# Last block of a transformer layer: x scaled one step behind its norm, projection quarters interleaved with norms, early feed-forward products in the banks of the residual sums

**Trace summary.** The page is one execution under the profiler, slowest core; times in us unless marked ns, Lnnn a source line. Parts: engine busy times, 40 slices in busy tenths (PEclk is TensorE's granted clock), DMA queues, the critical chain, the costliest instruction groups (busy, mean ns, idle before and its releaser), DMA issues. The chain is left out here.

```text
span 2823.9 us, 44247 instructions; the slowest of 8 cores (2811.3 to 2823.9 us)
## 1 busy us (share of the span) xinstructions
PE 2516.5 (89%) x14880; PEld 1241.1 (44%) x14880; DVE 1406.8 (50%) x2469; ACT 1120.3 (40%) x1673; POOL 568.4 (20%) x1556
## 2 busy tenths in 40 slices
PE   3786599999999989679999889868999999999998
PEld 1343244344443434346666654434444444444443
DVE  4322146568676679545546753424443344334335
ACT  1423277667676732144448851122111211211122
POOL 1546675534434312100000000000000000000000
PEclk8898799999999989799999999989999999999999
DMA  9999656656554334530227644224755454646523
GB/s 214 139 176 207 123 126 131 115 101 104 108 96 87 59 53 70 115 75 1 31 75 166 158 124 87 31 30 67 93 80 80 70 81 69 89 65 84 76 45 134
DMA packets 191931, 270.82 MB, mean 96 GB/s; under 512 B 54112, under 2 KB 153696, under 8 KB 185056
## 3 DMA queue, kind: packets, MB, share of 16 engines
q0 software_dynamic: 86096, 145.07, 35.7%
q1 hardware_dynamic: 105616, 122.92, 16.7%
HBM read 374.69 MB, written 38.34 MB: 146 GB/s over the span
## 5 line engine op out<-in xcount | busy, mean ns | idle before, releaser
L1692 DVE TENSOR_TENSOR x<-pw,x 128x512 f32<-128x512 f32 x544 | 373.9, 691 | 609.2 <-PE pw L1765 508.4
L1079 PE MATMUL pm<-wk,QdT 128*128 128x512 bf16 x2048 | 483.5, 385 | 1.2 <-ACT regM L920 1.2
L1821 PE MATMUL pq<-OT,regM 128*128 128x512 bf16 x2048 | 448.5, 381 | 7.4 <-ACT regM L1665 5.2
L1765 PE MATMUL pw<-regM,QdT 128*128 128x512 bf16 x2048 | 444.5, 379 | 0.0
L1012 DVE TENSOR_SCALAR_CACHE_REDUCE OT<-OT,bis 128x2048 uint8<-128x2048 f32 (+3 forms) x216 | 391.2, 1811 | 22.7 <-DVE bis L1024 1.2
L1261 ACT ACTIVATE P<-pS 128x1024 bf16<-128x1024 f32 (+7 forms) x352 | 284.9, 830 | 171.5 <-PE pS L1401 147.3
L1671 ACT ACTIVATE pq<-pq 128x512 f32<-128x512 f32 x128 | 74.5, 582 | 684.0 <-PE pq L1821 684.0
L1821 PEld LDWEIGHTS pq<-OT,regM 128*128 128x128 bf16 x2048 | 200.9, 98 | 251.3 <-issue 13.2
L1765 PEld LDWEIGHTS pw<-regM,QdT 128*128 128x128 bf16 x2048 | 200.1, 98 | 241.9
L943 ACT ACTIVATE regM<-pz 128x1024 bf16<-128x1024 f32 x288 | 279.9, 1028 | 63.6 <-PE pz L1107 62.9
L1079 PEld LDWEIGHTS pm<-wk,QdT 128*128 128x128 bf16 x2048 | 200.2, 99 | 232.3 <-issue 13.5
(11 more groups left out here) (232 smaller groups left out, 2759.3 us busy)
## 6 DMA issues: line engine op xcount, KB each, us to landing
m<-x_all SPq DMA_DIRECT2D x64, 512.0 KB, 5.1
QdT<-xT POOLq DMA_DIRECT2D x64, 512.0 KB, 6.3
regM<-w_up POOLq DMA_DIRECT2D x16, 2048.0 KB, 22.7
regM<-w_down POOLq DMA_DIRECT2D x16, 2048.0 KB, 16.2
Vd_scr<-regM SPq DMA_DIRECT2D x16, 516.0 KB, 10.8
V<-Vd_scr SPq DMA_DIRECT2D x8, 1032.0 KB, 8.4
wk<-xq SPq DMA_DIRECT2D x8, 1024.0 KB, 26.7
wk<-wk_side POOLq DMA_DIRECT2D x2, 4096.0 KB, 58.7
```

The lines of the kernel that those rows point to most:

```text
L1079: op = pe.matmul(pm[u % 2][:], lhsT=xB[t % 2][:, c, :], rhs=wk[:, c, 384 + 512 * i:896 + 512 * i], start=c == 0, stop=c == 15)
L1692: dve.tensor_tensor(out=xs_, in0=pw[k % 4][:], in1=xs_, op=ALU.add).then_inc(added.up(), 1)
L1765: op = pe.matmul(o_, lhsT=aT[ch % 2][:, fb, qs], rhs=wd[ch % 2][:, fb, g * 512:(g + 1) * 512], start=4 * i + fb == 0, stop=4 * i + fb == n ...
L1821: op = pe.matmul(pq[:, b * 512:b * 512 + 512], lhsT=wu[ch % 2][:, c, fb * 128:(fb + 1) * 128], rhs=hT[:, c, half * 512:half * 512 + 512], ...
```

**Starting point.**

| | us |
|---|---|
| three runs, median (lowest to highest) | 2835.49 (2826.40 to 2836.07) |
| the profiled execution, its time | 2826.61 |
| its span (slowest core of 2811.3 to 2823.9) | 2823.9 |
| TensorE busy in the span | 2516.5 (89%) |
| VectorE, ScalarE, GpSimd busy | 1406.8, 1120.3, 568.4 |

**Reference program.**

```python
x = x + jnp.concatenate([a, bb], axis=-1) @ w_out[l]
hc = rmsnorm(x, g_cross[l])
mem_n = rmsnorm(mem, g_mem[l])
x = x + memory_cross_attention(hc, mem_n, w_q_cross[l], w_k_cross[l], w_v_cross[l], w_o_cross[l])
hm = rmsnorm(x, g_mlp[l])
x = x + jnp.square(jax.nn.relu(hm @ w_up[l])) @ w_down[l]
...
return rmsnorm(x, g_final)
```

**Modification.** The scaling of x leaves step N and becomes a step X of its own, which stands later in the list. The quarters of W of tiles 4 to 7 and their norms stand between the attention products of the first half. SC follows a W or U product where it preceded it. Two of the Q products of the second half stand between the last transposes. The first eight U products (chunks 0 and 1, first half) take their turn in the four banks pw, with W, WO and D; TensorE then waits for the bank's earlier owner, which ScalarE frees if it was a U and VectorE otherwise. The second load of up weights is issued at WO(1, 0) in place of Q(1, 0).

```diff
--- before.py
+++ after.py
@@ -1502,19 +1502,21 @@
             def SC(half, h):
                 return [("S", half, h)]
 
-            order = W(0) + W(1) + N(0, 0) + W(2) + T(0, 0) + N(0, 1) + W(3) + T(0, 1) + N(0, 2)
-            order += W(4, 0) + W(5, 0) + T(0, 2) + N(0, 3) + W(6, 0) + W(7, 0) + T(0, 3) + Q(0)
+            def X(k, s):
+                return [("X", k, s)]
+
+            order = W(0) + W(1) + N(0, 0) + X(0, 0) + W(2) + T(0, 0) + N(0, 1) + X(0, 1) + W(3) + T(0, 1) + N(0, 2) + X(0, 2)
+            order += W(4, 0) + N(0, 3) + W(5, 0) + T(0, 2) + X(0, 3) + W(6, 0) + T(0, 3) + W(7, 0) + Q(0)
             for h in range(4):
-                order += SC(0, h) + W(4 + h, 1)
-            for s in range(4):
-                order += PV(s) + W(4 + s, 2) + TO(s)
-            order += WO(0) + W(4, 3) + N(1, 0) + N(0, 4) + WO(1) + W(5, 3) + T(1, 0) + T(0, 4) + N(1, 1) + N(0, 5)
-            order += WO(2) + W(6, 3) + T(1, 1) + T(0, 5) + N(1, 2) + N(0, 6) + WO(3) + W(7, 3) + T(1, 2) + T(0, 6) + N(1, 3) + N(0, 7)
-            order += T(1, 3) + T(0, 7) + Q(1)
+                order += W(4 + h, 1) + SC(0, h)
+            order += W(4, 2) + PV(0) + W(4, 3) + N(0, 4) + TO(0) + W(5, 2) + X(0, 4) + PV(1) + W(5, 3) + N(0, 5) + TO(1) + T(0, 4)
+            order += W(6, 2) + X(0, 5) + PV(2) + W(6, 3) + N(0, 6) + TO(2) + T(0, 5) + W(7, 2) + X(0, 6) + PV(3) + W(7, 3) + N(0, 7) + TO(3) + T(0, 6)
+            order += WO(0) + X(0, 7) + N(1, 0) + WO(1) + T(0, 7) + X(1, 0) + N(1, 1) + WO(2) + T(1, 0) + X(1, 1) + N(1, 2) + WO(3) + T(1, 1) + X(1, 2) + N(1, 3)
+            order += Q(1)[0:1] + T(1, 2) + X(1, 3) + Q(1)[1:2] + T(1, 3) + Q(1)[2:4]
             for h in range(4):
-                order += SC(1, h) + U(0, 0, h)
-            order += U(1, 0, 0) + PV(4) + U(1, 0, 1) + TO(4) + PV(5) + WO(4) + TO(5) + PV(6) + N(1, 4) + WO(5) + TO(6) + PV(7)
-            order += T(1, 4) + N(1, 5) + WO(6) + TO(7) + N(1, 6) + T(1, 5) + WO(7) + U(1, 0, 2) + T(1, 6) + N(1, 7) + U(1, 0, 3) + T(1, 7)
+                order += U(0, 0, h) + SC(1, h)
+            order += U(1, 0, 0) + PV(4) + U(1, 0, 1) + TO(4) + PV(5) + WO(4) + TO(5) + N(1, 4) + PV(6) + WO(5) + X(1, 4) + N(1, 5) + TO(6) + T(1, 4) + PV(7)
+            order += WO(6) + X(1, 5) + N(1, 6) + TO(7) + T(1, 5) + WO(7) + X(1, 6) + N(1, 7) + T(1, 6) + U(1, 0, 2) + X(1, 7) + T(1, 7) + U(1, 0, 3)
             order += U(0, 1) + U(1, 1)
             for ch in range(NCH - 2):
                 order += [("D", (ch,), s, g) for s in range(NQ) for g in range(4)] + U(ch + 2, 0) + U(ch + 2, 1)
@@ -1524,6 +1526,9 @@
 
             wturn, tturn, qturn = {}, {}, {}
             qbefore, qowner = {}, [0, 0]
+            early = [("U", ch, 0, fb) for ch in range(2) for fb in range(4)]
+            ring = [step for step in order if step[0] in ("W", "WO", "D") or step in early]
+            place = {step: k for k, step in enumerate(ring)}
             nq = nt = nw = 0
             for step in order:
                 if step[0] in ("W", "WO", "D"):
@@ -1535,6 +1540,9 @@
                 elif step[0] == "TO":
                     tturn[step] = nt
                     nt += 1
+                elif step in early:
+                    qturn[step] = (nq, None)
+                    nq += 1
                 elif step[0] in ("Q", "U"):
                     b = nq % 2
                     qturn[step], qbefore[step] = (nq, b), qowner[b]
@@ -1544,6 +1552,10 @@
                     qturn[step], qbefore[step] = (nq, 0), max(qowner)
                     nq += 1
                     qowner = [nq, nq]
+
+            def bank(step):
+
+                return pw[place[step] % 4][:] if step in place else pq[:, qturn[step][1] * 512:qturn[step][1] * 512 + 512]
 
             def wdone(*step):
 
@@ -1607,7 +1619,7 @@
                         elif step == ("WO", 0, 0):
                             w.wait_ge(w_full, wdone("W", 7, 2))
                             up(0)
-                        elif step == ("Q", 1, 0):
+                        elif step == ("WO", 1, 0):
                             w.wait_ge(w_full, wdone("W", 7, 3))
                             up(1)
                         elif step == ("U", 1, 0, 2):
@@ -1665,8 +1677,8 @@
                             act.activation(out=(PA, PB)[half][:, h, :, :].rearrange("p m q -> p (m q)"), in_=pq[:], func=AF.Exp, scale=128.0 ** -0.5).then_inc(q_ev.up(), 1)
                         elif kind == "U":
                             ch, half, fb = step[1:]
-                            k, b = qturn[step]
-                            p_ = pq[:, b * 512:b * 512 + 512]
+                            k = qturn[step][0]
+                            p_ = bank(step)
                             w.wait_ge(q_full, k + 1)
                             act.activation(out=p_, in_=p_, func=AF.Relu).then_inc(q_mid.up(), 1)
                             if ch < 2:
@@ -1689,22 +1701,25 @@
                                 w.wait_ge(x_in[s], 16)
                             w.wait_ge(w_full, k + 1)
                             xs_ = x1[:, s, g * 512:(g + 1) * 512]
-                            dve.tensor_tensor(out=xs_, in0=pw[k % 4][:], in1=xs_, op=ALU.add).then_inc(added.up(), 1)
+                            dve.tensor_tensor(out=xs_, in0=bank(step), in1=xs_, op=ALU.add).then_inc(added.up(), 1)
                         elif kind == "N":
                             k, s = step[1:]
                             j = nturn[step]
                             w.wait_ge(x_sq, j + 1)
                             dve.tensor_scalar(out=stx[:, k, s, 1:2], in0=stx[:, k, s, 0:1], scalar1=1.0 / D, scalar2=EPS, op0=ALU.mult,
                                               op1=ALU.add).then_inc(x_var.up(), 1)
-                            w.wait_ge(x_rs, j + 1)
-                            if k < 2:
-                                dve.tensor_scalar(out=xb[nb[step] % 2][:], in0=x1[:, s, :], scalar1=stx[:, k, s, 2:3], scalar2=None, op0=ALU.mult).then_inc(x_bf.up(), 1)
-                            else:
+                            if k == 2:
+                                w.wait_ge(x_rs, j + 1)
                                 w.wait_ge(f_in, 16)
                                 if s >= 2:
                                     w.wait_ge(st_y[s % 2], 16 * (s // 2))
                                 dve.scalar_tensor_tensor(out=y[s % 2], in0=x1[:, s, :], scalar=stx[:, k, s, 2:3], in1=gf, op0=ALU.mult,
                                                          op1=ALU.mult).then_inc(y_done.up(), 1)
+                        elif kind == "X":
+                            k, s = step[1:]
+                            j = nb["N", k, s]
+                            w.wait_ge(x_rs, j + 1)
+                            dve.tensor_scalar(out=xb[j % 2][:], in0=x1[:, s, :], scalar1=stx[:, k, s, 2:3], scalar2=None, op0=ALU.mult).then_inc(x_bf.up(), 1)
                         elif kind == "T":
                             k, s = step[1:]
                             u = tturn[step]
@@ -1739,15 +1754,22 @@
                 @block.tensor
                 def _(pe):
                     w = Once(pe)
+
+                    def free(w, before):
+                        if before[0] == "U":
+                            w.wait_ge(q_ev, qturn[before][0] + 1)
+                        else:
+                            w.wait_ge(added, wturn[before] + 1)
+
                     for step in order:
                         kind = step[0]
                         if kind in ("W", "WO", "D"):
                             s, g = step[-2:]
                             k = wturn[step]
                             qs = slice(s * 128, (s + 1) * 128)
-                            if k >= 4:
-                                w.wait_ge(added, k - 3)
-                            o_ = pw[k % 4][:]
+                            if place[step] >= 4:
+                                free(w, ring[place[step] - 4])
+                            o_ = bank(step)
                             if kind == "W":
                                 for c in range(16):
                                     op = pe.matmul(o_, lhsT=OT[:, c, qs], rhs=wo[:, g, c, :], start=c == 0, stop=c == 15)
@@ -1813,12 +1835,14 @@
                             op.then_inc(q_full.up(), 1)
                         elif kind == "U":
                             ch, half, fb = step[1:]
-                            k, b = qturn[step]
-                            w.wait_ge(q_ev, qbefore[step])
+                            if step in place:
+                                free(w, ring[place[step] - 4])
+                            else:
+                                w.wait_ge(q_ev, qbefore[step])
                             w.wait_ge(u_in[ch % 2], 16 * (ch // 2 + 1))
                             w.wait_ge(t_ev, tturn["T", 1, 4 * half + 3] + 2)
                             for c in range(16):
```

(2 more changed lines are left out.)

**Predicted.** TensorE was taken to set the end, with gains only ahead of 1954 us. The terms 22 + 9 + 3 + 3 = 37 us, less 2 for new waits, gave 35 us: 2800 us, range 2785 to 2817.

**Effect.** New time over old: 0.9911, so faster.

| | before | changed |
|---|---|---|
| median of 5 runs, us | 2836.07 | 2808.16 |
| ratio of the times, with its 95% interval | | 0.9911 (0.9890 to 0.9932) |
| profiled execution, its time and span, us | 2826.61, 2823.9 | 2798.50, 2797.0 |
| TensorE busy in the span, us | 2516.5 | 2488.0 |

The kernel became 0.9% faster, about 25 us.

The account below looks back on a forecast made before the run.

Parts of the forecast that it names:

- The ceiling: Ahead of 1954 us: 46 us of TensorE idle and 13 us of slower matmuls, about 59 us at most.
- The crowded stretch: 1804 to 1863 us, last W quarters, eight norms and transposes: 37 us instead of 59, a gain of 22 us.
- the score stretch: 1880 to 1911 us: four more banks let softmax and evictions hide under products, 9 of 9.8 us idle gained.
- the tail: The stretch to 1954 us, nearly bound by VectorE: of 9.1 us idle only 3 us gained.
- 3 around the first queries and attention products: The remaining 6 us of idle time, around the first queries and attention products, give 3 us.
- The rival of the forecast: 16 transposes each wait another 1287 ns of VectorE, shared banks delay, 21 us more: 2856 us; chance of slower 0.02.

**Why the prediction was right in sign and size, and where its sum was off.**

The forecast was 2800 us (2785 to 2817), 35 us under before. The kernel took 2808.16 us, about 25 us under it (0.9911, 0.9890 to 0.9932). The ceiling was read rightly: TensorE sets the end, its waits and slow clock ahead of the feed-forward part were all there was to win, and the part behind took 841.4 us in both kernels. Below, the block is the time from the first W product to the first D product, and all its times are of one core's profile. It fell from 309.2 to 281.2 us, by 28.0. By stretches the forecast was 7 us too high in the crowded one, 4 too low in the score stretch and 6 too high in the tail. That the total came so near is in part luck, since one miss took back some of the others.

**Main cause.** TensorE waited less for VectorE and for ScalarE. Up to the end of the second Q set it had waited 8.8 us for VectorE's additions and 10.2 us for its evictions of transposes, and behind that 10.5 us for ScalarE to free the two banks shared by Q, SC and U; in the changed kernel all of these are gone. Two parts of the change did it. The first is the new order: the scaling of x stands apart from its norm, so that VectorE's additions and evictions don't stand behind GpSimd's power and the scaling, and the work is interleaved. With the banks changed alone the block took 300.8 us, so the new order took off the other 19.6. It needs the later scaling: with only that taken back the block took 301.3 us, and the kernel was no longer measurably faster than before (ratio 0.9985, 0.9962 to 1.0007). The second is the banks of eight early products: changed alone they took 8.4 us off the block, and with only that taken back it took 292.4 us, 11.2 more.

**The crowded stretch (forecast 22 us, and 3 around the first queries and attention products).** From the first W product to the end of the second Q set the time fell from 205.7 to 187.6 us, so by 18.1 in place of 25. The direction was right: over the whole block VectorE's waits for GpSimd's power fell from 12.9 to 2.4 us. The term that was mis-sized is the idle time left to TensorE: the forecast left it 5 us in the crowd and 3 around it, and it was 13.9 us, 9.2 of them for one kind of step. The new order places the norm's mean ahead of the copy of the attention output's transposes. In one such place VectorE stands 2.25 us at that mean, waiting for ScalarE's square sum, while the copy behind it could run, and TensorE waits 3.06 us for the copy's PSUM bank. Over the block that happened five times, 10.8 us. With those two steps swapped at six tiles and nothing else changed, TensorE's idle time in this stretch was 8.3 us, the block fell from 281.2 to 269.5 us and the kernel to 0.9858 of before (0.9820 to 0.9897). That is about 40 us under before.

The Trainium skill, "PSUM — Partial Sum Buffer", section "Engine vs sequencer instructions", calls the queues of ScalarE, VectorE and GpSimdE strictly first in, first out. By that rule an instruction that waits holds up all behind it, and the trace agrees: 2.25 us of idle VectorE with a ready copy behind.

**The score stretch (forecast 9 us).** Four SC and five U products between the second Q set and the first PV of the second half fell from 32.1 to 18.8 us. The cause was as forecast: more banks let the exponential and the squares run under other products, and TensorE's idle time went from 10.6 us to nothing. The term was too small since it counted idle time alone: TensorE's busy time fell by another 2.6 us, from 21.46 us at clock 0.95 to 18.84 at 1.00. This part is only half the banks' doing. With the two shared banks put back and the new order kept, the stretch took 31.4 us, 11.3 of them idle, but the clock was 1.00 there too and TensorE was busy 20.11 us. That run also shows that having U ahead of its SC is not enough; whether the banks would do it with SC ahead of U was not tried.

**The tail (forecast 3 us gained).** From that PV to the first D product the time grew by 3.3 us, from 71.5 to 74.8: the term failed in sign. Transposes there waited 1.6 us for the scaled x before and 7.2 us in the changed kernel. The mean ahead of the copy costs time here as well (swapping the two brings 74.8 to 71.9). The banks have a small share: with them put back the tail took 73.6 us. In the old order they cost more, 76.4 against 71.5, where one early product waited 3.0 us for VectorE to free its bank; in the changed kernel no product of the tail waits so.

**The interleaving of the W quarters.** The forecast gave it, with the later scaling, the whole credit for the crowded stretch. With the banks changed in all four, the block took, from the lowest to the highest core (cores 0 to 3 in the first and third kernel, all in the others): old order and scaling behind the norm 296.2 to 300.8 us; old order and later scaling 288.8 to 294.4; interleaved and scaling behind the norm 301.3 to 302.6; both 281.0 to 282.9. So the later scaling alone brings about 11 us by the medians, the interleaving alone nothing, and on top of the later scaling the interleaving brings about 8 more. Up to 3.9 of these 8 us is one wait in the old order for scalings that had no product ahead of them. The 8 us also hold smaller moves that were not tried apart: SC behind a W product, two Q products between the last transposes, the earlier load.

**The rival of the forecast** (each transpose waits through another 1287 ns, 2856 us) came true only in small: transposes wait for the scaled x 7 times, 11.8 us in all, against 2 times and 5.5 us before. What the later scaling set free is larger.

**What stays open.** Why the later scaling is worth so much even with the copy ahead of the norm (a block of 269.5 us with it, 288.6 without) is shown only in so far as the waits of TensorE move to the evictions and additions that stand behind the scaling. How much of it is VectorE's 0.8 us wait for each power and how much the order of the longer operations was not separated. Nor was the copy ahead of the norm tried in the old order.

**What to carry to other kernels.**

Where a chain runs from engine to engine and back (square sum, mean, power, scaling), give each of its visits to a shared in-order engine a place of its own, and put behind every visit only work that can wait as long as that visit. Above all, what frees a bank that TensorE needs next belongs ahead of it. When summing up a reordering, look in the new list for each step that waits on another engine, read what stands directly behind it, and price that; the mean work per engine told the possible gain here, and one kind of pair, swapped at six tiles, held 12 us of it. Count the clock with the idle time: where waits go, the busy time falls, too.

**What the runs showed of the hardware.**

A wait of some 3 us cost more than its length here. In the changed kernel TensorE was busy only 0.57 us from 1791.9 to 1795.5 us, with the granted clock still at 1.00, and in the 5.7 us behind it the clock was 0.70, so that part of the products there ran at the lower level, 1.2 GHz. The same pair came again at the next tile, as these windows show (slowest core):

```profile
1801.20:1805.20 4.00, 4.00 (x29) 2.11 (x27) 2.88 (x6) 0.00 (x0) 0.00 (x0) 1.00 0.00 0
1805.20:1808.90 3.70, 0.64 (x13) 0.49 (x10) 1.39 (x4) 2.00 (x2) 0.40 (x1) 1.00 0.00 0
1808.90:1814.60 5.70, 5.48 (x26) 2.69 (x28) 2.09 (x2) 0.00 (x0) 0.15 (x1) 0.70 0.00 0
```

By these rows that is, as an estimate, 5.7 x 0.3 = 1.7 us for each such wait, beside the wait itself. Shorter waits did not always do so: with the banks put back, eight waits of at most 1.5 us in 31.4 us left the clock at 1.00, while before, under much the same waits, core 0 was busy 2.49 of the 4 us from 1882 us on at clock 1.00 and then had 0.60 in the next 4 us.

The Trainium skill, "TensorE: Matmul & The Clock Gate", section "What's actually happening", describes a gate that takes the clock by how busy the engine has been of late. By that, a product behind a pause pays for the pause, and the rows agree.
